# Separate rounded buffers for chunks 2 and 3, a ring without holes, and side work on later chunks in a hybrid decoder block

### What does this kernel compute?

```python
u = rms_norm(h, g_mix_norm[l])
proj = u @ w_in[l]
a_conv, q, k, v, gates = split(proj)          # 2048 | 1024 | 128 | 128 | 2048 columns
# conv branch: val * sigmoid(gate), 31 taps, layer norm, silu, projection
y_conv = conformer_conv_branch(a_conv, ...)
q, k = partial_rotary(q, positions), partial_rotary(k, positions)
y_attn = sliding_window_sink_attention(q, k, v, attn_sinks[l]) @ w_attn_out[l]
g_conv, g_attn = split(sigmoid(gates))
h = h + (g_conv * y_conv + g_attn * y_attn) @ w_out[l]
u2 = rms_norm(h, g_ffn_norm[l])
h = h + moe_ffn(u2, ...)                      # top 4 of 32 experts
return rms_norm(h, g_final)
```

### What was edited?

Chunks 2 and 3 are rounded into two buffers of their own, in the region that later holds the first rows of Q. The upper part of chunk 2 is made before the rounding of the input, that of chunk 3 behind it. Products 0 and 1 run their upper terms in turn, behind 14 matmuls of 128 columns whose result is not used. POOL waits for all lower parts of the input before chunk 2. Ring slots are counted without chunks 26 and 27. Conv taps and sums move to later chunks, the mean matmul from ahead of gate product 7 to behind gate product 8, the variance matmul from ahead of gate product 11 to ahead of 12; the silu work on ACT, which is tied to the same constant, moves with it.

```diff
-I_MEAN, I_VAR = 7, 11
+I_MEAN, I_VAR = 8, 12
...
 def loads(n):
-    return n // NSLOT + 1 - (n > SKIP[0] and n % NSLOT >= SKIP[0] % NSLOT)
+    return (used(n) - 1) // NSLOT + 1
+def slot_of(n):
+    return (used(n) - 1) % NSLOT
 def upper(t, n):
+    if 2 <= n < NSLOT:
+        return t.hi_first[n - 2]
     return (t.hi_early if n < C_LATE else t.hi_late)[(used(n) - 1) % 2]
...
-TAP_AT = {first + x: (block, x) for block, first in enumerate((4, 8, 12, 15, 19, 23, 26, 31)) for x in range(3)}
-TAP_AT.update({28 + x: (6, x) for x in range(3)})
-del TAP_AT[26], TAP_AT[27]
-SUM_AT = {18: (1, 2), 22: (3,), 30: (4, 5), 34: (6,), 35: (7,)}
+TAP_AT = {n: (block, x) for block, ns in enumerate(((4, 5, 6), (8, 9, 10), (12, 13, 14), (16, 17, 18), (20, 21, 22), (24, 25, 28),
+                                                     (30, 31, 32), (33, 34, 35))) for x, n in enumerate(ns)}
+SUM_AT = {15: (1,), 19: (2,), 23: (3,), 29: (4,), 33: (5,), 36: (6, 7)}
...
             for n in range(C_KV, C_GATE + NSLOT):
                 if n not in SKIP:
-                    if n - NSLOT not in SKIP:
-                        sp.wait_ge(t.s_prod, used(n - NSLOT))
-                    sp.dma_start(t.wring[:, n % NSLOT, :], t.d_dense[n]).then_inc(t.s_w[n % NSLOT], 16)
+                    sp.wait_ge(t.s_prod, used(n) - NSLOT)
+                    sp.dma_start(t.wring[:, slot_of(n), :], t.d_dense[n]).then_inc(t.s_w[slot_of(n)], 16)
...
+            pool.wait_ge(t.s_lo, KB)
             for n in range(2, C_COUT):
                 if n not in SKIP:
-                    weight_rest(n % NSLOT, upper(t, n), used(n))
+                    weight_rest(slot_of(n), upper(t, n), used(n))
...
+            weight_upper(2, upper(t, 2), 16)
             for k in range(KB):
                 act.wait_ge(t.s_uT, k + 1)
                 act.activation(t.u_hi[:, k, :], t.uT[:, k, :], ACT.Copy).then_inc(t.s_hi, 1)
+            weight_upper(3, upper(t, 3), 16)
...
-                weight_upper((n + 2) % NSLOT, upper(t, n + 2), 16 * loads(n + 2))
+                if n + 2 >= NSLOT:
+                    weight_upper(slot_of(n + 2), upper(t, n + 2), 16 * loads(n + 2))
...
-            pe.wait_ge(t.s_wlo, 1)
-            upper_terms(0, range(KB))
+            for _ in range(14):
+                pe.matmul(bank[4][:, 0:P], t.diag[:, :], t.diag[:, :], start=True, stop=True)
+
             pe.wait_ge(t.s_wlo, 2)
-            upper_terms(1, range(6))
+            for k in range(KB):
+                upper_terms(0, [k])
+                upper_terms(1, [k])
             lower_terms(0)
-            upper_terms(1, range(6, KB))
             lower_terms(1)
...
-                s, i = n % NSLOT, n - C_GATE
-                if i == I_MEAN:
-                    pe.wait_ge(t.s_csum, KB - 1)
-                    pe.matmul(bank[6][:, :], t.kf[:, K_MEAN:K_MEAN + P], t.csum[:, 0, :], start=True, stop=True).then_inc(t.s_stat, 1)
+                s, i = slot_of(n), n - C_GATE
...
                 product(bank[gate_bank(n)][:, :], s, upper(t, n), used(n), t.u_hi, t.u_lo)
+                if i == I_MEAN:
+                    pe.wait_ge(t.s_csum, KB - 1)
+                    pe.matmul(bank[6][:, :], t.kf[:, K_MEAN:K_MEAN + P], t.csum[:, 0, :], start=True, stop=True).then_inc(t.s_stat, 1)
...
+        t.hi_first = (big_r[:, 0:1024], big_r[:, 1024:2048])
```

More of the change, by code:

```diff
@@ L219, in _ @@
                     sp.wait_ge(t.s_prod, (r - 1) * NSLOT + s - 1)
-                    sp.dma_start(t.wring[:, s, :], t.d_dense[bass.ds(r * NSLOT + s, 1)].rearrange("a p n -> (a p) n")).then_inc(t.s_w[s], 16)
+                    sp.dma_start(t.wring[:, slot_of(C_GATE + s), :], t.d_dense[bass.ds(r * NSLOT + s, 1)].rearrange("a p n -> (a p) n")).then_inc(t.s_w[slot_of(C_GATE + s)], 16)
             sp.wait_ge(t.s_prod, used(C_WOUT - 1))
@@ L297, in _ @@
                 if k == KB // 2:
-                    weight_rest(C_COUT % NSLOT, upper(t, C_COUT), used(C_COUT))
+                    weight_rest(slot_of(C_COUT), upper(t, C_COUT), used(C_COUT))
                 rest(t.cv, t.cv_hi, t.cv_lo, k, KB + k + 1)
             for n in range(C_COUT + 1, C_AOUT + 2):
-                weight_rest(n % NSLOT, upper(t, n), used(n))
+                weight_rest(slot_of(n), upper(t, n), used(n))
             for k in range(KB):
                 n = C_AOUT + 2 + k
-                weight_rest(n % NSLOT, upper(t, n), used(n))
+                weight_rest(slot_of(n), upper(t, n), used(n))
                 rest(t.mix, t.mix_hi, t.mix_lo, k, 2 * KB + k + 1)
             for n in range(C_WOUT + 2, N_CHUNK):
-                weight_rest(n % NSLOT, upper(t, n), used(n))
+                weight_rest(slot_of(n), upper(t, n), used(n))
             for part in (3, 4):
@@ L391, in _ @@
                 m = n + NSLOT
-                weight_upper(m % NSLOT, upper(t, m), 16 * loads(m))
+                weight_upper(slot_of(m), upper(t, m), 16 * loads(m))
                 if m in TAP_AT:
@@ L443, in _ @@
                                    scale=t.chan[:, V_GLN + k:V_GLN + k + 1]).then_inc(t.s_lna, 1)
-            weight_upper(C_COUT % NSLOT, upper(t, C_COUT), 16 * loads(C_COUT))
+            weight_upper(slot_of(C_COUT), upper(t, C_COUT), 16 * loads(C_COUT))
             exponentials(1)
@@ L456, in _ @@
                 if u == 0:
-                    weight_upper((C_COUT + 1) % NSLOT, upper(t, C_COUT + 1), 16 * loads(C_COUT + 1))
+                    weight_upper(slot_of(C_COUT + 1), upper(t, C_COUT + 1), 16 * loads(C_COUT + 1))
                 elif u % 2 and u > 1:
@@ L460, in _ @@
                     act.wait_ge(t.s_prod, used(n - 2))
-                    weight_upper(n % NSLOT, upper(t, n), 16 * loads(n))
+                    weight_upper(slot_of(n), upper(t, n), 16 * loads(n))
             n = C_AOUT + 1
             act.wait_ge(t.s_prod, used(n - 2))
-            weight_upper(n % NSLOT, upper(t, n), 16 * loads(n))
+            weight_upper(slot_of(n), upper(t, n), 16 * loads(n))
             act.wait_ge(t.s_pt, 2 * NU)
@@ L593, in _ @@
                     pe.wait_ge(t.s_evac, r * 4 + s - 3)
-                    product(bank[s][:, :], s, upper(t, s), r * 4 + s + 1, t.u_hi, t.u_lo)
+                    product(bank[s][:, :], s, upper(t, NSLOT + s), r * 4 + s + 1, t.u_hi, t.u_lo)
             for n in range(C_KV, SKIP[0]):
                 pe.wait_ge(t.s_evac, n - 3)
-                product(bank[n % NSLOT][:, :], n % NSLOT, upper(t, n), used(n), t.u_hi, t.u_lo)
+                product(bank[n % NSLOT][:, :], slot_of(n), upper(t, n), used(n), t.u_hi, t.u_lo)
             pe.wait_ge(t.s_kf, 16)
             for n in range(C_GATE, C_COUT):
-                s, i = n % NSLOT, n - C_GATE
-                if i == I_MEAN:
-                    pe.wait_ge(t.s_csum, KB - 1)
-                    pe.matmul(bank[6][:, :], t.kf[:, K_MEAN:K_MEAN + P], t.csum[:, 0, :], start=True, stop=True).then_inc(t.s_stat, 1)
+                s, i = slot_of(n), n - C_GATE
                 if i == I_VAR:
@@ L665, in half_product @@
                     pe.wait_ge(t.s_merge, x // 2)
-                product(bank[7][:, :], n % NSLOT, upper(t, n), used(n), t.cv_hi, t.cv_lo, ks=range(x % 2 * 4, x % 2 * 4 + 4))
+                product(bank[7][:, :], slot_of(n), upper(t, n), used(n), t.cv_hi, t.cv_lo, ks=range(x % 2 * 4, x % 2 * 4 + 4))
             for u in range(NU):
@@ L683, in _ @@
                     pe.wait_ge(t.s_merge, KB + n - C_AOUT - NSLOT + 1)
-                product(bank[n % NSLOT][:, :], n % NSLOT, upper(t, n), used(n), t.o_hi, t.o_lo)
+                product(bank[n % NSLOT][:, :], slot_of(n), upper(t, n), used(n), t.o_hi, t.o_lo)
             pe.wait_ge(t.s_merge, 2 * KB)
@@ L693, in _ @@
                         tok, col = slice(j * P, (j + 1) * P), slice(c * SEQ, (c + 1) * SEQ)
-                        mm = parts(bank[2 * j + c][:, :], t.mix_hi[:, k, tok], t.mix_lo[:, k, tok], upper(t, n)[:, col], t.wlo[:, n % NSLOT, col],
+                        mm = parts(bank[2 * j + c][:, :], t.mix_hi[:, k, tok], t.mix_lo[:, k, tok], upper(t, n)[:, col], t.wlo[:, slot_of(n), col],
                                    k == 0, k == KB - 1)
```

### What did one profiled run look like?

How to read it: one execution, slowest core, us unless ns; L and a number is a source line. 1 busy time by engine, 2 the same in 40 slices (tenths; PEclk the granted TensorE clock), 3 DMA queues, 4 the chain that set the end, 5 groups by cost and what they waited for, 6 DMA issues and landing times.

```text
span 1529.7 us, 34249 instructions
## 1 busy us (share of the span) xinstructions
PE 1392.9 (91%) x12957; PEld 742.3 (49%) x12958; DVE 710.7 (46%) x1747; ACT 598.4 (39%) x1198; POOL 332.9 (22%) x222
## 2 busy tenths in 40 slices
PE   6999898899999989999999999999799898999982
PEld 4888676566777333344443433334334333344331
DVE  7999978787215522323223422333233322323237
ACT  4544435654326234323333432334323433334233
POOL 2778786411652000000000000000000000000000
PEclk9999999999999999999999999999999999999996
DMA  4222222111339699999999999999999999999996
GB/s 173 96 96 83 96 83 69 42 42 42 106 118 386 254 365 426 428 428 407 377 411 428 426 428 419 427 429 426 428 428 414 427 414 426 426 394 406 427 425 262
DMA packets 51521, 473.95 MB, mean 310 GB/s; under 512 B 9248, under 2 KB 9632, under 8 KB 26912
## 3 DMA queue, kind: packets, MB, share of 16 engines
q1 hardware_dynamic: 41856, 455.19, 72.0%
q0 software_dynamic: 8480, 16.79, 2.9%
q10 hardware_dynamic: 1152, 1.54, 0.3%
HBM read 470.34 MB, written 16.78 MB: 318 GB/s over the span
## 4 chain that ended last, share of the span: by engine, by line
PE 58%; DMA 22%; DVE 8%; issue 5%; POOL 3%; ACT 3%; DVEq 0%; SPq 0%; POOLq 0%; ACTq 0%
PE bank L1136 27%; DMA big<-in_d_w 20%; PE bank L1162 12%; PE bank L533 12%; POOL ring_r L247 2%; DVE bank L803 1%; PE bank L1148 1%; PE bank L1129 1%; DMA y_rows<-mix,sidx 1%; PE bank L642 1%; PE bank L1120 1%; PE bank L655 1%; DVE negm L849 1%; POOL big L259 1%; DVE sm L846 1%
## 5 line engine op out<-in xcount | busy, mean ns | idle before, releaser
L1136 PE MATMUL bank<-big,ring 128*32 128x512 f32 x4992 | 573.2, 605 | 54.6 <-DMA big<-in_d_w 35.5
L1136 PEld LDWEIGHTS bank<-big,ring 128*32 128x32 f32 x4992 | 152.7, 111 | 391.2 <-issue 338.1
L1162 PE MATMUL bank<-big,mix 128*32 128x256 f32 x4992 | 287.6, 381 | 4.2 <-DMA big<-in_d_w 4.2
L1162 PEld LDWEIGHTS bank<-big,mix 128*32 128x32 f32 x4992 | 163.5, 110 | 99.2 <-DMA big<-in_d_w 8.5
L1094 ACT ACTIVATE mix<-bank,sgate 32x256 f32<-32x256 f32 x384 | 178.8, 466 | 66.4 <-PE bank L1162 42.7
L1082 ACT ACTIVATE ring<-ring 128x256 f32<-128x256 f32 x96 | 40.0, 416 | 314.2 <-DVE ring L1295 314.2
L1029 POOL DMA_INDIRECT ring<-u_rows,gidx x34 | 34.4, 1011 | 573.9 <-PE bank L1129 562.5
L1079 ACT ACT_TABLE_LOAD x32 | 41.1, 1283 | 239.0 <-PE bank L1120 239.0
L533 PE MATMUL bank<-mix_r,sm_r 128*128 128x512 f32 x304 | 121.3, 399 | 7.4 <-POOL ring_r L247 7.4
L533 PE MATMUL bank<-mix_r,ring_r 128*128 128x512 f32 x320 | 124.5, 389 | 0.0
L533 PE MATMUL bank<-uT_r,sm_r 128*128 128x512 f32 x304 | 118.4, 390 | 0.0
(11 more groups left out here) (290 smaller groups left out, 1715.5 us busy)
## 6 DMA issues: line engine op xcount, KB each, us to landing
big<-in_d_w SPq DMA_DIRECT2D x192, 2048.0 KB, 19.4
ring<-in_d_dense SPq DMA_DIRECT2D x66, 512.0 KB, 3.2
big<-y_rows SPq DMA_DIRECT2D x2, 2048.0 KB, 21.7
xT<-in_d_xT SPq DMA_DIRECT2D x4, 512.0 KB, 5.7
uT<-in_d_x SPq DMA_DIRECT2D x1, 2048.0 KB, 8.7
u_rows<-xT SPq DMA_DIRECT2D x4, 512.0 KB, 3.6
xT<-y_rows SPq DMA_DIRECT2D x1, 2048.0 KB, 14.9
xT<-y_rows SPq DMA_DIRECT2D x4, 512.0 KB, 5.5
```

The lines of the kernel that those rows point to most:

```text
L1136: mm = pe.matmul(halves(bank[g][c * G:(c + 1) * G, :], FC), t.xe[:, k, PLACE[g]:PLACE[g] + G], cols, start=(k == 0), stop=(k == KB - 1), t ...
L1162: mm = pe.matmul(bank[PY[g % 2]][c * G:(c + 1) * G, 0:FC], t.aT[:, g, x, b * G:(b + 1) * G], t.w2[:, b, x, c * FC:(c + 1) * FC], start=(b ...
```

### What were the times without the change?

| What | Value |
|---|---|
| time, median of 3 | 1531.21 us (1531.12 to 1531.6) |
| profiled execution | 1531.51 us, span 1529.7 us |
| PE / DVE / ACT / POOL busy in the span | 91% / 46% / 39% / 22% |
| PE busy in 210 to 290 us | 68.5 of 80 us |
| DVE busy in 70 to 190 us | 111.1 of 120 us |
| first attention value matmul (L655) | 285.61 us |

### What was expected?

Up to the attention, PE's products waiting for POOL's lower parts, then DVE's conv taps and layer norm, bound the kernel. Silu's 7.7 us against 3 to 5 us of lead gave likeliest +2.3 us, 1533.5 us, range 1527.0 to 1537.5.

### Did it help?

New time over old: 1.0017, so close to no change.

The changed kernel took 1535.22 us (median of 20 runs), the kernel before 1531.63 us beside it. The ratio is 1.0017 with a 95% interval of 1.0011 to 1.0023: slower by some 2.6 us. The two medians alone lie 3.6 us apart, a ratio of 1.0023, at the upper end of that interval. The profiled execution of the changed kernel has a span of 1532.1 us, against 1529.7.

The account below looks back on a forecast made before the run.

Parts of the forecast that it names:

- 7.7 us of silu: On ACT, four more silu rows (6.1 us) plus next chunk's eviction and rounding (about 1.6) behind the rounding at 260.64: 7.7 us more.
- 3 to 5 us of lead: Layer norm's reciprocal (247.33 before) and the last rotary rows, which release the rounding at 260.64, come 3 to 5 us earlier.
- the lead is kept better: Case in which the score masks, at 268.56 us before, start at the same time instead of 3 to 4 us later.
- the conv ends within 2 us of before: Conv on DVE keeps its pace, about 21 us a block; its last block ends within 2 us of before.
- Chunk 35: On PE, with most waits for POOL removed and an earlier start, chunk 35 should start about 8 us earlier.
- the mean matmul came: Mean matmul, at 209.01 us before, moves two products back and comes at about 213 us.
- The score masks: Score masks ahead of the attention, at 268.56 us before, start 3 to 4 us later.
- the shift passed through the attention unchanged: All that follows the score masks, the experts included, shifts with them.
- The way to a faster kernel: POOL, freed of its waits, brings rotary rows 12 us forward instead of 4, paying the silu and leaving 4 us: 1527 us.

### Why was the prediction right, and where it erred?

The prediction was 1533.5 us, 2.3 us above the kernel before; the ratio measured gives 2.6 us. The main cause is the one it named. That the totals lie so close is in part luck: by its own terms, 7.7 us of silu less 3 to 5 us of lead, the loss was 2.7 to 4.7 us, which it lowered to 2.3 for the case that the lead is kept better. In the trace the loss was 4.16 us at the score masks, and a gain behind them, for which it had no term, took 1.35 us off.

**Main cause: the silu on ACT moved behind a wait.** The constant that places the variance matmul also places the silu, eight rows that ACT works through as the layer norm on DVE delivers them. With it at 12 instead of 11, ACT meets, ahead of the first silu row, the rounding of weight chunk 42, which waits for all rotary rows (the rows of Q and K that rotary makes, the last of them on DVE behind the layer norm). Forecast: 7.7 us more behind that rounding. Measured from the start of the rounding to the end of the last silu row: 260.64 to 267.92 before, 257.17 to 272.08 after, 7.28 against 14.91 us, so 7.63 more. That it is the cause was shown both ways. With only the first four silu rows put back ahead of the rounding, the changed kernel has ratio 0.9985 and starts the attention at 282.44 us instead of 288.40. With only those four rows put behind it, the kernel before has ratio 1.0068; part of that is a further delay of product 43, which the change does not have.

**The lead that pays part of it.** The forecast was that the reciprocal of the layer norm and the last rotary rows come 3 to 5 us earlier. At the last rotary rows the lead was 3.5 us (257.17 against 260.64). But the way there was not the one forecast. The reciprocal came 1.3 us earlier (246.06 against 247.33). The other 2.2 us came from the eight multiplies of the layer norm on DVE, 4.91 us instead of 7.11. Before, a POOL subtraction, that of chunk 41, ran beside them; after, PE and ACT were further ahead and it had run already. The multiplies and the subtraction before, from the timelines of DVE and POOL:

```profile
250.72 7.11 DVE L832 TENSOR_TENSOR big<-big,rstd 128x512 f32<-128x512 f32 x8
250.76 2.92 POOL L247 TENSOR_TENSOR ring_r<-ring,sm_r 128x1024 fp32r<-128x1024 f32 x1 [1.08 <-ACT sm_r L323]
```

and after:

```profile
249.45 4.91 DVE L843 TENSOR_TENSOR big<-big,rstd 128x512 f32<-128x512 f32 x8
242.62 2.86 POOL L252 TENSOR_TENSOR ring_r<-ring,sm_r 128x1024 fp32r<-128x1024 f32 x1
```

So that term was right in sum and wrong in its parts, which is luck too.

**The step that failed: the conv ends within 2 us of before.** DVE's last conv add ended at 209.67 us instead of 205.44, 4.2 us later. DVE's groups by line from 36 to 210 us (busy us, mean ns, idle before), before:

```profile
L797 DVE TENSOR_TENSOR big<-big x8 | 12.2, 1526 | 6.0 <-DVE big L808 6.0
L808 DVE TENSOR_TENSOR big<-big,odd 128x512 f32 x8 | 6.6, 823 | 3.0 <-POOL odd L274 2.3
```

and after, where the add is L819 and the gating multiply L808:

```profile
L819 DVE TENSOR_TENSOR big<-big,odd 128x512 f32 x8 | 18.0, 2245 | 2.1 <-POOL odd L279 1.1
L808 DVE TENSOR_TENSOR big<-big x8 | 6.2, 770 | 6.0 <-DVE big L819 6.0
```

The eight adds that close a conv block went from 6.6 to 18.0 us, the eight gating multiplies from 12.2 to 6.2: 5.4 us more, less 0.9 of idle time. The moved taps put POOL's subtractions beside the closing adds: with the old tables of taps and sums put back into the changed kernel the adds took 11.5 and the multiplies 8.2 us, and the conv ended at 204.9.

The late conv came back to PE. ACT's taps for chunk 33 waited 4.60 us for the gating of the last block (190.54 us), POOL summed those taps ahead of the lower part of chunk 34, and PE waited 1.75 us for that. The lead of PE was 7.5 us at product 32 (184.9 against 192.41) and 5.7 at product 34. Chunk 35 started at about 203.2 us instead of 210.13, 6.9 us earlier where about 8 was forecast, and the mean matmul came at 214.2 us where 213 was forecast. What the change would gain without that collision was not tried. The moved taps and sums are still a gain: with the old tables put back into the changed kernel the ratio rose from 1.0017 to 1.0056, because the taps of the last block then block ACT and POOL two chunks sooner, and product 32 starts at 191.88 us, almost where it did before.

**From the masks to the end.** The score masks were forecast 3 to 4 us later and were 4.16 later: 7.63 more silu less 3.47 of lead. The attention started only 2.79 us later. Between them one small negation on DVE took 0.17 us instead of 1.52. Before, it ended at 271.82, together with a POOL subtraction that ran to 271.79; after, no subtraction runs there:

```profile
270.30 1.52 DVE L849 TENSOR_SCALAR negm<-mx 128x4 f32<-128x4 f32 x1
```
```profile
274.46 0.17 DVE L860 TENSOR_SCALAR negm<-mx 128x4 f32<-128x4 f32 x1
```

Later negations show the same: the one that starts at 313.82 us after takes 1.86 us and ends at 315.68, with a POOL subtraction that ends at 315.67, and the two before it (302.05 and 307.91), with no subtraction beside them, take 0.17. No run was made for this gain alone. The first expert weight load was issued at 457.42 instead of 454.60 us, 2.82 later, so the shift passed through the attention unchanged, as forecast, and the span grew by 2.4 us.

**The other side.** The way to a faster kernel that the prediction named, rotary rows 12 us earlier, did not come: they were 3.5 us earlier. PE's own lead ended there too, in the wait of 4.7 us for chunk 42. The kernel can be faster than before by another way that was shown, by 0.15%: the first four silu rows ahead of the rounding, with the rest of the change kept.

### What carries over to other kernels?

A constant that names a step often places several engines' work at once: when it moves, go through each engine's own order and see what now stands behind a wait that it stood ahead of. In these traces ACT did not pass a waiting instruction (the silu stood behind a rounding that waited 8.70 us, though its first row was ready), so work that is ready should be issued ahead of a wait for something later. Here four rows in front of or behind one wait were worth 5.96 us of the attention's start, while the rest of the change brought 3.17. A lead of PE pays only as far as the engines behind it follow: of 5.7 us at product 34, 1.3 were left at the reciprocal on DVE.

### What was not expected of the hardware?

A DVE instruction that is held up by POOL is shown as busy, not as waiting. The closing add of a conv block takes 0.69 us where nothing runs beside it. In the changed kernel one of them, on DVE's timeline, and the POOL subtraction beside it, on POOL's:

```profile
142.37 2.32 DVE L819 TENSOR_TENSOR big<-big,odd 128x512 f32 x1
```
```profile
141.74 2.39 POOL L252 TENSOR_TENSOR ring_r<-ring,sm_r 128x1024 fp32r<-128x1024 f32 x1 [0.36 <-ACT sm_r L329]
```

The subtraction ends at 144.13, and the add at 144.69, about as if it had begun when POOL was done. The Trainium skill, "SBUF — State Buffer", section "SBUF: two separate sides", says that DVE (with two SBUF inputs, against a GpSimd instruction that reads SBUF) and GpSimd share a port pair as an exclusive lock, held for the whole instruction, and that the loser fully blocks. The trace agrees: the add and the subtraction both read SBUF rows, and the add takes 2.32 us instead of 0.69. The conv taps that accumulate in PSUM (L803 before, L814 after, 176 of them) stay at 0.75 us on average in both kernels.

With the 14 unused matmuls ahead of the first products TensorE's clock stayed up; no run leaves them out alone. PE's windows, before and after (busy of each engine, then the granted clock, DMA share and GB/s):

```profile
20.00:30.00 10.00, 10.00 (x42) 8.14 (x41) 9.83 (x18) 4.83 (x9) 0.00 (x0) 0.92 0.04 10
```
```profile
20.00:30.00 10.00, 9.88 (x44) 7.88 (x43) 9.93 (x15) 6.30 (x10) 2.98 (x2) 1.00 0.09 28
```

Before, PE had been idle for 5.77 us ahead of its first product (2.65 after), and the first matmuls followed each other by 0.43 us, the 1.2 GHz level, up to about 21.2 us, then by 0.23. After, they go by 0.23 us from 18.59 us on, the 2.4 GHz level. All of the new start together bought little: product 2 starts at 29.58 us instead of 32.62, and product 4 at 41.87, only 1.7 us earlier than before (32.62 and two products of 5.48 us). PE waits 1.1 us there for POOL's lower part, and ACT rounds that chunk only at 38.31 us, behind a wait of 5.18 us for DVE's rotary tables.
